# The further tiles of an expert in nested counted loops on TensorE, in the first layer of a mixture of experts

## The chip, the cores and the metric

One core of one Trainium2 chip runs the whole kernel. The metric is the time of one execution on the device, in microseconds. Three runs of the kernel before gave 1070.66, 1076.07 and 1081.16 us; their median is 1076.07 us. One more execution was profiled; it took 1072.85 us, and its profile spans 1071.3 us.

## The reference

Two layers over 256 latent tokens and 256 context tokens of width 1024, all in float32. Layer 0 mixes tokens with a Conformer convolution module, layer 1 with windowed attention; behind each mixer stands a mixture of experts (MoE). Layer 0's MoE serves all 512 tokens, layer 1's the 256 latent ones. There are 16 experts with an inner width of 512, and every token goes to two of them:

```python
def _grouped_moe(h, router_w, router_b, w_gate, w_up, w_down):
    gates = _route(h, router_w, router_b).astype(h.dtype)   # two experts of one group of four
    y = jnp.zeros_like(h)
    for e in range(N_EXPERTS):
        act = jax.nn.silu(h @ w_gate[e]) * (h @ w_up[e])
        y = y + gates[:, e:e + 1] * (act @ w_down[e])
    return y
```

The routing is known only when the router has run, so the number of tokens that an expert gets is data.

## The kernel before

The kernel is written per engine: five instruction streams with semaphores between them. The program calls the layers l=0 and l=1; the change is in l=0.

**Tiles and units.** The rows of an expert are packed into tiles of 64 (l=0) or 32 (l=1) rows (`TILES`, `MAXJ` = 8 tiles at most in both). A unit is one tile of one expert. Each expert has one unit at least, and the register `n` says how many further ones it has (loaded from `more` on line 1019). Half of the array's columns (l=0) or a quarter (l=1) hold one tile, so `GRP` is 2 or 4 and as many parts of the output run side by side.

**A unit on TensorE** (`unit`, line 993) is, in order: wait for this unit's transposed rows; `gate_up` (line 936: 16 matmuls in l=0, 32 in l=1, each of two records in the profile); `x_T`, the transposes (line 798) of the next unit's rows; in l=1 `spread` (line 975) for the unit before; the wait for `d_in` and `ht_ready`, and `down` (line 948) for the unit before, whose weights may be another expert's; the wait for `h_ready`; `h_T`, the transposes of this unit's activations; and the add to the counter `at_unit` (line 1014). VectorE and ScalarE copy, apply SiLU and multiply in between; the wait for `h_ready` is for a VectorE product (line 1383).

**An expert on TensorE** (`expert`, line 1016) is one unit whose `down` uses the slot of the expert before, and then `n` further units on its own slot. In l=1 these stand in two nested counted loops with an If in each (lines 1023 to 1028). In l=0 they stand in three bodies: one under `n > 0` (line 1030), one under `n > 1` (line 1032), and one in a counted loop under `n > 2` (lines 1034 to 1036). Expert 0 comes ahead of the loop over experts; the loop (line 1041) has five turns of three experts, 1 to 15, so the program holds four experts' code for each layer.

**The weights** are loaded by SyncE into a ring of three slots (`moe_weights`, line 371; `refill`, line 417). The gate and up weights of expert e are issued when those of expert e-1 have landed and TensorE has done the gate/up of all units of expert e-3; its down weights are issued when TensorE has done the down of those units. Each is 2 MB (line 374). Other engines walk over the units with their own loops (`units`, line 321) and do not depend on how TensorE's loops are written.

Of the kernel before, what the change touches and what calls it, by code (L numbers as in the profile page):

```python
# [40 lines left out]
TILES = (64, 32)  # L41
NTOK = (NT * P, NX * P)
MAXJ = tuple(n // t for n, t in zip(NTOK, TILES))
# [60 lines left out]
def backbone(nc, x, c, ctx_in, c_ctx, w_mod, b_mod, norm1_g, norm2_g, w_pw1, b_pw1, w_dw, b_dw, ln_g, ln_b,  # L104
# [9 lines left out]
    with es:  # L114
        def sb(name, shape, dt=FP32):
            return es.enter_context(nc.sbuf_tensor(name, shape, dt))
# [57 lines left out]
        slot = sb("slot", [P, 2, NT], I32)  # L174
# [619 lines left out]
        def _(pe):  # L794
# [99 lines left out]
            def keep_x(qs):  # L894
                for q in qs:
                    nc.tensor.matmul(acc[q][:, :].rearrange("p (t d) -> p t d", t=NX), ident, xr[:, 0:NX, q * GD:(q + 1) * GD], start=True, stop=False)
# [31 lines left out]
            def gate_up(l, slot):  # L928

                g = GRP[l]  # L930
                n = KD // g
                xt = XT[l].rearrange("p (j q t) -> p j q t", j=n, q=g)
                for q in range(g):
                    for j in range(n):
                        for h in range(g):
                            last = nc.tensor.matmul(bank[0][TILES[l] * h:TILES[l] * (h + 1), 0:2 * F // g].rearrange("p (u f) -> p u f", u=2), xt[:, j, q, :],  # L936
                                                    gu_w[slot][:, :, n * q + j, h * F // g:(h + 1) * F // g], start=(q + j == 0), stop=(q + j == g + n - 2))
                last.then_inc(gu_ps[l], 1)

            def down(l, slot):  # L940

                g = GRP[l]
                n = F // P // g
                ht = HT[l].rearrange("p (j q t) -> p j q t", j=n, q=g)
                for q in range(g):
                    for j in range(n):
                        for h in range(g):
                            last = nc.tensor.matmul(bank[2][TILES[l] * h:TILES[l] * (h + 1), 0:D // g], ht[:, j, q, :],  # L948
                                                    d_w[slot][:, n * q + j, h * D // g:(h + 1) * D // g], start=(q + j == 0), stop=(q + j == g + n - 2))
                last.then_inc(d_ps[l], 1)  # L950

            def x_T(l):
                n = KD // GRP[l]
                transposes(bank[4], [Xs[l][:, j * P:(j + 1) * P] for j in range(n)], xt_ps[l])

            def pick_rows(l, n):

                g, tile, nt = GRP[l], TILES[l], NTOK[l] // P
                for t in range(nt):
                    for q in range(g):  # L960
                        last = nc.tensor.matmul(bank[4][tile * q:tile * (q + 1), 0:D // g], pick[:, t * P + n * tile:t * P + (n + 1) * tile],  # L961
                                                h2[l][:, t, q * D // g:(q + 1) * D // g], start=(t == 0), stop=(t == nt - 1))
                last.then_inc(picked_ps, 1)

            def h_T(l):
                n = F // P // GRP[l]
                rows = H[l].rearrange("p (c j) -> p j c", j=n)
                transposes(bank[6], [rows[:, j, :] for j in range(n)], ht_ps[l])

            def spread(final=False):  # L970
                tile = TILES[1]
                for t in range(NX):
                    for q in range(GRP[1]):
                        grp = slice(tile * q, tile * (q + 1))
                        last = nc.tensor.matmul(acc[q][:, t * GD:(t + 1) * GD], Am[grp, t * P:(t + 1) * P], Ym[grp, :], start=False, stop=final and t == NX - 1)  # L975
                return last

            def moe(l):
                pe.wait_ge(routed, l + 1)
                pe.reg_mov(at_unit, 0)  # L980
                pe.wait_ge(pick_ready, l + 1)
                pick_rows(l, 0)
                if l == 1:
                    keep_x((0,))
                pe.wait_ge(x_ready[l], 1)
                x_T(l)
                if l == 1:
                    pe.wait_ge(diag_ready, 1)
                    nc.tensor.matmul(bank[2][:, :], ones, slot_diag, start=True, stop=True).then_inc(rows_ps, 1)
                    pe.wait_ge(diag_ready, 3)  # L990
                    nc.tensor.matmul(bank[6][:, :], ones, wt_diag, start=True, stop=True).then_inc(rows_ps, 1)

                def unit(slot, down_slot, down_use):
                    u = pe.snap(at_unit)
                    pe.wait_ge(xt_ready[l], u + 1)
                    gate_up(l, slot)
                    if down_use is None:
                        pick_rows(l, 1)
                    pe.wait_ge(x_ready[l], u + 2)
                    x_T(l)  # L1000
                    if down_use is not None:
                        if l == 1:
                            pe.wait_ge(y_ready_m[l], u)
                            pe.wait_ge(a_ready, u)
                            spread()
                        pe.wait_ge(d_in[down_slot], 16 * down_use)
                        pe.wait_ge(ht_ready[l], u)
                        pe.wait_ge(y_ready_m[l], u)
                        down(l, down_slot)
                    pe.wait_ge(h_ready[l], u + 1)  # L1010
                    if l == 1 and down_use is None:
                        pe.wait_ge(rows_copied, 2)
                    h_T(l)
                    pe.reg_add(at_unit, at_unit, 1)

                def expert(e, r, use, prev_use):

                    slot, prev_slot = RING[l][r % SLOTS], RING[l][(r - 1) % SLOTS]
                    n = pe.value_load(more[0:1, bass.ds(e, 1)], min_val=0, max_val=MAXJ[l] - 1)
                    pe.wait_ge(gu_in[slot], 32 * use)  # L1020
                    unit(slot, prev_slot, prev_use)
                    if TILES[l] == 32:
                        with pe.If(n > 0):
                            with pe.Fori(0, (MAXJ[l] + 1) // 3) as o:
                                with pe.If(o * 3 < n):
                                    with pe.Fori(0, 3) as j:
                                        with pe.If(o * 3 + j < n):
                                            unit(slot, slot, use)
                        return
                    with pe.If(n > 0):  # L1030
                        unit(slot, slot, use)
                        with pe.If(n > 1):
                            unit(slot, slot, use)
                            with pe.If(n > 2):
                                with pe.Fori(3, MAXJ[l]) as j:
                                    with pe.If(j < n + 1):
                                        unit(slot, slot, use)

                before = [USES[l][RING[l][r]] for r in range(SLOTS)]
                expert(0, 0, before[0] + 1, None)  # L1040
                with pe.Fori(0, (NE - 1) // SLOTS) as i:
                    for r in range(SLOTS):
                        new = (r + 1) % SLOTS
                        expert(i * SLOTS + (r + 1), r + 1, i + (before[new] + 1 + (r + 1) // SLOTS), i + (before[r] + 1))
                u = pe.snap(at_unit)
                last_slot = RING[l][(NE - 1) % SLOTS]
                if l == 1:
                    pe.wait_ge(y_ready_m[l], u)
                    pe.wait_ge(a_ready, u)
                    spread().then_inc(spread_ps, 1)  # L1050
                pe.wait_ge(d_in[last_slot], 16 * (USES[l][last_slot] + (NE - 1) // SLOTS + 1))
                pe.wait_ge(ht_ready[l], u)
                pe.wait_ge(y_ready_m[l], u)
                down(l, last_slot)
                if l == 0:
                    nc.tensor.transpose(bank[6][:, 0:P], ident, ident).then_inc(moe_done, 1)
                pe.wait_ge(y_ready_m[l], u + CREDIT)
                if l == 1:
                    pe.wait_ge(a_ready, u + CREDIT)
                    spread(True).then_inc(spread_ps, 1)  # L1060
# [477 lines left out]
```

## Time and profile before

| what | value |
|---|---|
| median of three runs | 1076.07 us |
| the profiled execution | 1072.85 us |
| its span | 1071.3 us |
| TensorE matmuls busy | 887.8 us, 83% |
| TensorE weight loads busy | 397.3 us, 37% |
| VectorE, ScalarE, GpSimd busy | 405.2, 232.1, 193.0 us |
| mean granted clock of TensorE | 0.914 |
| MoE of l=0, first gate/up to last down | about 312 to 591 us |
| MoE of l=1, first gate/up to last down | about 801 to 1060 us |

Times in a profile are microseconds from the start of the span. PE is TensorE's matmuls, PEld its weight loads; PEldq marks the sequencer of that stream, whose branches, register operations and waits are not counted as busy. SPq is SyncE as it issues DMAs. "Issue" as the releaser of an idle time means that the engine waited for nothing that the profile shows. The granted clock is 1.00 at 2.4 GHz and 0.50 at 1.2 GHz.

### The profile page before, as it was taken

What the parts mean: (1) busy time and instruction counts of PE and PEld (TensorE: products, weight loads), DVE (VectorE), ACT (ScalarE), POOL (GpSimd) and SP (SyncE); (2) the same over time, 40 slices, a digit from 0 to 9 for tenths busy, and PEclk for the clock granted to TensorE, in tenths of its full rate; (3) what the DMA queues carried; (4) which work ended last, traced back from release to release, by engine and by line L of the source; (5) the groups of instructions that cost most, each with busy time, mean ns of one, the idle gap of its engine ahead of it and who ended that gap; (6) DMA issues with size and microseconds to landing.
All of it is one profiled execution on the core that took longest, in us unless ns stands there. A gap on an engine that the chain in (4) does not pass through costs nothing.

```text
span 1071.3 us, 15117 instructions
## 1 busy us (share of the span) xinstructions
PE 887.8 (83%) x5759; PEld 397.3 (37%) x5760; DVE 405.2 (38%) x932; ACT 232.1 (22%) x468; POOL 193.0 (18%) x237
## 2 busy tenths in 40 slices
PE   3999999699668899999998199898878887547785
PEld 2533343234332233333332044465334443224442
DVE  2297888647431111112111234684432321111223
ACT  3153544422300000000000232485230000000001
POOL 0176776600030111111110500000011000000000
PEclk9899999889779899999999589999969997787988
DMA  9999675994749999768999814602387799999941
GB/s 360 346 373 423 259 329 211 360 413 191 287 187 369 422 420 421 262 236 353 396 422 447 302 50 177 236 1 70 141 339 272 285 383 409 408 408 409 407 197 40
DMA packets 67854, 321.90 MB, mean 300 GB/s; under 512 B 4975, under 2 KB 13215, under 8 KB 51294
## 3 DMA queue, kind: packets, MB, share of 16 engines
q1 hardware_dynamic: 54560, 278.41, 65.4%
q0 software_dynamic: 12736, 42.35, 10.4%
q8 instruction: 29, 0.48, 0.2%
q10 hardware_dynamic: 510, 0.51, 0.2%
q14 instruction: 19, 0.16, 0.0%
HBM read 299.15 MB, written 22.18 MB: 300 GB/s over the span
## 4 chain that ended last, share of the span: by engine, by line
PE 59%; DMA 22%; SPq 5%; DVE 5%; issue 4%; ACT 3%; POOL 1%; POOLq 0%; DVEq 0%; ACTq 0%
DMA W<-in_moe_w_up 19%; PE bank L936 16%; PE bank L890 8%; PE bank L853 8%; PE bank L948 7%; PE bank L1078 5%; SPq L346 4%; PE bank L869 2%; PE bank L798 2%; PE bank L1110 2%; DMA E<-in_w_mod 2%; PE bank L975 2%; PE bank L1127 2%; POOL P L505 1%; PE bank L961 1%
## 5 line engine op out<-in xcount | busy, mean ns | idle before, releaser
L936 PE MATMUL bank<-W,P 128*32 128x256 f32 (+1 forms) x2240 | 270.8, 500 | 70.0 <-DMA W<-in_moe_w_up 48.4
L936 PEld LDWEIGHTS bank<-W,P 128*32 128x32 f32 (+1 forms) x2240 | 105.7, 132 | 211.7 <-issue 187.3
L1364 DVE COPY P<-bank 128x256 f32<-128x256 f32 (+1 forms) x44 | 24.3, 552 | 321.6 <-PE bank L798 321.6
L948 PE MATMUL bank<-W,P 128*32 128x256 f32 (+1 forms) x1120 | 127.4, 453 | 0.6 <-DVE P L1392 0.6
L853 PE MATMUL bank<-W 128*128 128x512 f32 x256 | 114.8, 608 | 1.5 <-DVE W L1184 1.5
L505 POOL TENSOR_TENSOR P<-P,prod 128x512 f32<-128x512 f32 x80 | 101.8, 1272 | 53.0 <-ACT prod L634 42.6
L697 ACT ACTIVATE P<-bank 128x128 f32<-128x128 f32 (+1 forms) x46 | 15.1, 329 | 405.7 <-PE bank L936 405.6
L1219 DVE SCALAR_TENSOR_TENSOR bank<-vpad,par,bank 128x512 f32<-128x512 f32 x144 | 96.1, 748 | 0.0
L890 PE MATMUL bank<-W,P 128*128 128x512 f32 x192 | 85.6, 609 | 6.6 <-ACT P L650 5.9
L853 PEld LDWEIGHTS bank<-W 128*128 128x128 f32 x256 | 49.2, 194 | 66.5 <-issue 64.3
L948 PEld LDWEIGHTS bank<-W,P 128*32 128x32 f32 (+1 forms) x1120 | 46.2, 119 | 62.9 <-issue 50.7
L540 POOL DMA_DIRECT2D P<-xs_d x46 | 25.5, 556 | 218.9 <-DVE P L1374 196.2
L634 ACT ACTIVATE prod<-vpad,par 128x512 f32<-128x512 f32 x80 | 56.0, 719 | 34.8 <-POOL P L505 34.8
L544 POOL DMA_DIRECT2D xs_d<-E x42 | 22.3, 532 | 225.2 <-ACT E L703 224.1
L1078 PE MATMUL bank<-W,P 128*128 128x512 f32 x128 | 57.1, 605 | 1.7 <-ACT P L610 1.7
L890 PEld LDWEIGHTS bank<-W,P 128*128 128x128 f32 x192 | 37.4, 196 | 54.3 <-issue 51.8
L798 PE MATMUL bank<-small,P 128*128 128x128 f32 x210 | 45.2, 305 | 4.7 <-DVE P L1383 2.6
L798 PEld LDWEIGHTS bank<-small,P 128*128 128x128 f32 x210 | 25.2, 155 | 61.6 <-issue 53.6
L532 POOL DMA_INDIRECT xs_d<-P,slot x4 | 3.9, 987 | 182.4 <-DVE slot L1337 181.5
L1078 PEld LDWEIGHTS bank<-W,P 128*128 128x128 f32 x128 | 24.6, 195 | 31.6 <-issue 31.6
L1392 DVE COPY P<-bank 128x128 f32<-128x128 f32 (+1 forms) x46 | 16.1, 349 | 52.7 <-PE bank L798 52.7
L869 PE MATMUL bank<-W,cs 128*32 128x512 f32 x288 | 32.5, 594 | 0.4 <-DMA E<-in_w_mod 0.4
(256 smaller groups left out, 795.1 us busy)
## 6 DMA issues: line engine op xcount, KB each, us to landing
W<-in_moe_w_gate SPq DMA_DIRECT2D x32, 2048.0 KB, 10.5
W<-in_moe_w_up SPq DMA_DIRECT2D x32, 2048.0 KB, 15.2
W<-in_moe_w_down SPq DMA_DIRECT2D x32, 2048.0 KB, 17.5
W<-in_w_mod SPq DMA_DIRECT2D x16, 2048.0 KB, 11.7
W<-in_w_mod SPq DMA_DIRECT2D x12, 1024.0 KB, 15.8
xs_d<-prod POOLq DMA_DIRECT2D x1, 8704.0 KB, 44.1
W<-in_conv_w_pw SPq DMA_DIRECT2D x8, 1024.0 KB, 13.7
W<-in_attn_w_qkv SPq DMA_DIRECT2D x1, 6144.0 KB, 24.5
```

Of the source, the lines that this page charges most:

```text
L346: sp.dma_start(pw1[q][:, :, h, :], w_pw1[0].rearrange("(j p) n -> p j n", p=P)[:, :, h * D + q * 256:h * D + (q + 1) * 256]).then_inc(pw1_ ...
L505: nc.gpsimd.tensor_tensor(u[:, m, :], u[:, m, :], prod[:, n % PB, :], ALU.add).then_inc(prod_added, 1)
L540: pool.dma_start(X[l][b], xs_d[bass.ds(at, tile), :].rearrange("t (q c) -> (t q) c", q=g)).then_inc(x_landed[l][b], 16)
L634: nc.scalar.activation(to.rearrange("p (s t) -> p s t", s=2), vpad[:, m % 2, :, k:k + SEQ], ACT.Copy, scale=wdw[:, k, m:m + 1]).then_inc(p ...
L798: last = nc.tensor.transpose(dst[:, i * P:(i + 1) * P], src, ident)
L853: last = nc.tensor.matmul(bank[b][:, :], pw1[m // 2][:, j, half, m % 2 * P:(m % 2 + 1) * P], hT0[:, j, :], start=(n == 0), stop=(n == KD - 1))
L869: last = nc.tensor.matmul(bank[0][32 * g:32 * g + 32, :], c_wide[m][q], modk_w[m % 2][q][:, g * HALF:(g + 1) * HALF], start=(m == 0 and q ...
L890: last = nc.tensor.matmul(bank[2 * t + half][:, :], lhs[:, j, t * P:(t + 1) * P], rhs[:, j, half * HALF:(half + 1) * HALF], start=(j == 0) ...
L936: last = nc.tensor.matmul(bank[0][TILES[l] * h:TILES[l] * (h + 1), 0:2 * F // g].rearrange("p (u f) -> p u f", u=2), xt[:, j, q, :], gu_w[ ...
L948: last = nc.tensor.matmul(bank[2][TILES[l] * h:TILES[l] * (h + 1), 0:D // g], ht[:, j, q, :], d_w[slot][:, n * q + j, h * D // g:(h + 1) * ...
L1078: last = nc.tensor.matmul(bank[b][:, :], hT1[:, j, t * P:(t + 1) * P], wqkv[:, j, cols * HALF:(cols + 1) * HALF], start=(j == 0), stop=(j ...
L1219: conv.then(V_.scalar_tensor_tensor(to, tap, wdw[:, k, m:m + 1], to, ALU.mult, ALU.add))
```

## The change

In l=0 too, the further units of an expert are now taken in the nest of counted loops that l=1 has. One body stands in the program in place of three, for each of the four experts' codes. No other line changes, and no other engine's program.

```diff
                     unit(slot, prev_slot, prev_use)
-                    if TILES[l] == 32:
-                        with pe.If(n > 0):
-                            with pe.Fori(0, (MAXJ[l] + 1) // 3) as o:
-                                with pe.If(o * 3 < n):
-                                    with pe.Fori(0, 3) as j:
-                                        with pe.If(o * 3 + j < n):
-                                            unit(slot, slot, use)
-                        return
                     with pe.If(n > 0):
-                        unit(slot, slot, use)
-                        with pe.If(n > 1):
-                            unit(slot, slot, use)
-                            with pe.If(n > 2):
-                                with pe.Fori(3, MAXJ[l]) as j:
-                                    with pe.If(j < n + 1):
+                        with pe.Fori(0, (MAXJ[l] + 1) // 3) as o:
+                            with pe.If(o * 3 < n):
+                                with pe.Fori(0, 3) as j:
+                                    with pe.If(o * 3 + j < n):
                                         unit(slot, slot, use)
```

`(MAXJ[l] + 1) // 3` is 3 in both layers.

## Rows read from the trace of the kernel before

**Rows 1.** The page, its chain that ended last: shares by engine.

```profile
PE 59%; DMA 22%; SPq 5%; DVE 5%; issue 4%; ACT 3%; POOL 1%; POOLq 0%; DVEq 0%; ACTq 0%
```

**Rows 2.** Timeline of TensorE, l=0: start, duration, instructions, [idle before, releaser].

```profile
393.58 7.09 PE L936 MATMUL bank<-W,P 128*64 128x512 f32 x32
...
401.18 3.65 PE L948 MATMUL bank<-W,P 128*64 128x512 f32 x16
404.77 0.51 PE L798 MATMUL bank<-small,P 128*128 128x128 f32 x2
405.20 7.09 PE L936 MATMUL bank<-W,P 128*64 128x512 f32 x32
...
505.24 0.66 PE L798 MATMUL bank<-small,P 128*128 128x128 f32 x4
```

**Rows 3.** Chain of waits, and TensorE's timeline, at l=0's end.

```profile
488.21 17.59 DMA W<-in_moe_w_up
...
558.43 15.06 DMA W<-in_moe_w_up
...
573.61 8.78 PE L936 MATMUL bank<-W,P 128*64 128x512 f32 x32 [3.81 <-DMA W<-in_moe_w_up]
```

**Rows 4.** Timeline of SyncE: issues of gate weights.

```profile
377.90 0.37 SPq L374 DMA_DIRECT2D W<-in_moe_w_gate  x1
...
470.67 0.38 SPq L374 DMA_DIRECT2D W<-in_moe_w_gate  x1
...
505.98 0.37 SPq L374 DMA_DIRECT2D W<-in_moe_w_gate  x1
```

**Rows 5.** Lines 1030, 1032, 1034, whole span: count, ns min/median/max, first and last start.

```profile
L1030 PEldq COMPARE_BRANCH  x16: 84/216/5386, 325.4 to 584.7; - x16
L1032 PEldq COMPARE_BRANCH  x4: 79/150/230, 403.0 to 507.7; - x4
L1034 PEldq COMPARE_BRANCH  x2: 222/222/222, 437.9 to 472.8; - x2
```

**Rows 6.** Line 1025 (If in l=1's nest) and line 1041 (loop over experts).

```profile
L1025 PEldq COMPARE_BRANCH  x18: 77/214/221, 816.8 to 1054.2; - x18
L1041 PEldq COMPARE_BRANCH  x10: 76/208/240, 367.0 to 1054.8; - x10
```

**Rows 7.** Line 1014, the counter's add, in three short stretches.

```profile
L1014 PEldq ALU_OP  x1: 32/32/32, 402.9 to 402.9; - x1
L1014 PEldq ALU_OP  x1: 36/36/36, 1013.6 to 1013.6; - x1
L1014 PEldq ALU_OP  x1: 32/32/32, 854.4 to 854.4; - x1
```

**Rows 8.** Timeline of TensorE in l=1.

```profile
858.18 3.66 PE L936 MATMUL bank<-W,P 128*32 128x256 f32 x64 [2.09 <-issue]
...
1008.08 3.66 PE L936 MATMUL bank<-W,P 128*32 128x256 f32 x64
...
1018.18 5.01 PE L936 MATMUL bank<-W,P 128*32 128x256 f32 x64 [2.87 <-issue]
...
1055.16 1.24 PE L975 MATMUL bank<-E 32*128 32x256 f32 x8 [2.32 <-issue]
```

**Rows 9.** Windows: busy us by engine, then granted clock, DMA share, GB/s.

```profile
1055.20:1057.20 2.00, 2.00 (x20) 1.26 (x20) 0.05 (x1) 0.00 (x0) 0.00 (x0) 0.50 0.04 8
```

**Rows 10.** DMA queues, 300 to 372 us: TensorE's instruction queue, blocks, MB, share.

```profile
q8 instruction: 8, 0.13, 0.8%
```

**Rows 11.** First jumps of lines 1030 (l=0) and 1023 (l=1), by stretch.

```profile
L1030 PEldq COMPARE_BRANCH  x1: 1132/1132/1132, 349.8 to 349.8; - x1
L1030 PEldq COMPARE_BRANCH  x1: 5386/5386/5386, 361.4 to 361.4; - x1
L1023 PEldq COMPARE_BRANCH  x1: 629/629/629, 863.8 to 863.8; - x1
```

**Rows 12.** Timeline of TensorE behind the third jump.

```profile
368.27 9.14 PE L936 MATMUL bank<-W,P 128*64 128x512 f32 x32 [4.57 <-issue]
```

## The prediction

> **What bounds the kernel now.** I read the chain of waits first: TensorE holds 59% of it and DMA 22% [rows 1]. The edit touches only TensorE's instruction stream in the MoE stage of the first layer (l=0, tiles of 64 rows), so I went to the timeline of TensorE there. A steady unit is 32 gate/up matmul records, 4 transposes in a gap of 0.6 us, 16 down records and 2 transposes; the next unit starts 11.62 us after the one before, with no idle time [rows 2]. Every idle microsecond of TensorE there is therefore on the path, until the chain changes hands: from 488.21 on it is five weight loads one behind the other, each issued when the one before has landed, and TensorE waits 3.81 us for the last [rows 3]. The issues of SyncE show what feeds them [rows 4]: the gate load at 470.67 comes 17 us ahead of the first of the five and waited for TensorE's count of served units (the load before it had long landed), and the one at 505.98 had both causes nearly together: its predecessor landed at 488.21 + 17.59 = 505.8, and TensorE's 16th unit ended its gate/up at 505.24 [rows 2].
>
> The second layer's MoE (l=1, tiles of 32) already runs the nest of counted loops that the edit puts into l=0, with the same bounds, 3 and 3. So the trace prices both forms.
>
> **How often the code is run.** The three old conditionals were evaluated 16, 4 and 2 times [rows 5]: 4 of 16 experts have further tiles, two of them one (n=1), two of them two (n=2), and none went into the old inner loop. With the times of those branches the order is: experts 5 (n=1, left at 403.0), 6 (n=2, 437.9), 7 (n=2, 472.8), 9 (n=1, 507.7). Six further units, 22 in all. Experts 6 and 9 are the last of a turn of the outer loop of three experts.
>
> **Removed and added, step by step.**
>
> 1. *Leaving an expert without further tiles*: one taken branch before and after. Nothing changes but the distance jumped (step 4).
>
> 2. *Leaving an expert with n=1 or n=2.* Afterwards the sequencer must run the nest empty: both loop levels go on to count 3 and each pass evaluates an If. For n=1 that is 10 branches, 8 of them taken (214 ns the median [rows 6]); for n=2, 8 branches. Rows of l=1 give the whole price with value load and wait: from the counter's add at 1013.6 to the next unit's first matmul at 1018.18, 4.58 us (n=1); from 854.4 to 858.18, 3.78 us (n=2) [rows 7, 8]. The cover is the lead of the sequencer: in l=0 it passes the last wait at 402.9 while the down matmuls still run, and the next unit is due at 405.20, a lead of 2.30 us [rows 7, 2]. The old exit fits into it (no idle time). So the new exit moves the next unit by 4.58 - 2.30 = 2.28 us, and by 3.78 - 2.30 = 1.48 us. At experts 6 and 9 the turn of the outer loop, hidden before, comes on top: a branch of 0.21 us [rows 6] and two register steps, which I put at 0.1 together, 0.31 us. Sum: 2.28 + (1.48 + 0.31) + 1.48 + (2.28 + 0.31) = 8.1 us. Entering the loops costs nothing: l=1's further unit at 1008.08 starts without idle time. Bounds: below 0, if l=0 has more lead than this; above 4.58 and 3.78 each, lead lost wholly, 17.3 us with the two turns.
> The Trainium skill (Advanced Engine Details and Errata, Control Flow Timing) gives about 108 ns for a compare-and-branch. By that figure, an estimate, the exits would be some 0.8 and 0.6 us cheaper each and the sum 5.3 us; the rows say 214 ns for a taken one, so I stay with the rows.
>
> 3. *The clock after the idle time.* In l=1, after 2.87 us idle the gate/up took 5.01 (not 3.66) us; after 2.09 us it took 3.66; after 2.32 us the granted clock was 0.50, the lower level of 1.2 GHz [rows 8, 9]. The idle times to come are 2.2 us at expert 5 and 2.5 at expert 9, 1.7 and 1.4 at the others. I count a fall at 5 and 9, none at 6 and 7. A fall in l=0 costs 8.78 - 7.09 = 1.7 us [rows 3, 2]. So +3.4 us; bounds 0 and 4 falls, 6.8 us.
>
> 4. *Less code.* TensorE's instruction queue brought 8 blocks of 16 KB in 300 to 372 us, and none was needed again in the later turns [rows 10]. In that first turn each expert has n=0 and jumps over three bodies never run. A body is 32 + 4 + 16 + 2 = 54 matmul records [rows 2] and a weight load for each, so the jump is some 330 instructions. The second of these jumps took 1132 ns, the third 5386 [rows 11], against some 210 when warm. The third left TensorE idle for 4.57 us, and the next gate/up took 9.14 us [rows 12]: with the 0.08 us by which records overlap the unit started 4.65 us late, and its gate/up ended another 9.14 - 7.09 = 2.05 us late, 6.7 us in all. Afterwards the jump is over one body, some 120 instructions. The nearest row is l=1's cold jump over one body of 230 instructions: 629 ns [rows 11], which the lead covers. I take that value, so the 6.7 us go; the other end is 5386 ns, nothing gained. But the next unit needs weights that land at 377.90 [rows 4]: it can start at 378.0 in place of 368.27 + 9.14 + 4.53 = 381.94, so 3.9 us are gained, and TensorE now idles 2.7 us before it, which costs a fall of 1.7. Net -2.25 us.
>
> **The sum along both chains.** Displacement of TensorE: -2.25 after expert 4, +1.7 after expert 5, +3.5 after 6, +5.0 after 7. The load issued at 505.98 now waits for TensorE: 505.24 + 5.0 + 0.16 of issue = 510.4, 4.4 us later (its predecessor, held by the load at 470.67 + 3.5, has landed by 509.5). Expert 9's exit (2.59 + 1.7) brings the end of TensorE's next gate/up to 505.24 + 11.62 + 5.0 + 4.3 = 526.2; a load takes 15 to 18 us [rows 3], so the one issued at 510.4 lands at about 527: covered. So the last weights land 4.4 us later, at 578.0; TensorE alone would be there at 505.24 + 6 x 11.62 - 7.09 + 9.3 = 577.2, so it idles under 1 us and the last gate/up takes 7.09 instead of 8.78 us: -1.7. Result +2.7 us at the end of the stage, which passes through to the end: nothing in the code behind it changes. The profiled execution took 1072.85 us (span 1071.3 and 1.5 around it): 1075.6. It lies 3.2 us under the median of the runs, 1076.07, so the median becomes 1078.8, as a round figure 1079.
>
> **The rivals.**
>
> *A, forecast, +2.7 us* (0.40).
>
> *B, the cold jump stays* (0.22): another alignment or a fetch that starts only at the jump, 5.39 us as before. For it: in the old trace the second jump already waited and I can't see where blocks begin. Against it: l=1's 629 ns. TensorE's displacement is then 4.0 after expert 5, 5.8 after 6, 7.3 after 7; the late load moves by 6.7, less 1.7 at the end: +5.0, median 1081.1.
> The Trainium skill (Runtime: NRT & Kernel Launch, Instruction fetch mechanics) says that a taken branch whose target lies outside the current window of two pages forces a fetch before work goes on. By that rule the turns of the outer loop would miss each time, in both kernels; the trace disagrees, a turn takes 208 ns [rows 6].
>
> *C, the exits are cheap* (0.20): the clock never falls, or the lead in l=0 is longer than its rows show (the sequencer may run further ahead there, as a record lasts longer). For it: 2.2 us idle lies between a row that fell and one that did not. Without any fall the displacement is -3.9, -1.7, +0.1, +1.6, the late load moves by 1.0 and the stage ends within 1 us of before. With hidden exits it ends 3.9 us sooner, median 1072.2.
>
> *D, slower* (0.13): shorter code shifts everything TensorE runs later, l=1's loop too, to other block boundaries, and a jump like the one of 629 ns there becomes a full miss. Price of one: 5.39 - 0.21 and a fall of 1.7, 6.9 us, all of it on the path in l=1's first turn, as long as weight loads have not yet taken over the chain. With A one gives +9.6, two +16.5; with B one gives +11.9. It decides from two on, or one beside B: median 1088 to 1093. For it: such a miss is in the trace once, and nothing says that it is tied to its place. Against it: in all of l=1 none is there.
>
> *E, nothing of it is seen* (0.05): both sides at their small ends, under 1 us.
>
> **The numbers.** Likeliest: 1079. The runs of the kernel before spread by 10 us, so about 1% (10.8 us) is what can be told from no change. A to C give 1072 to 1081 for the median; with the last 3 us of spread on each side, and D with one miss, the range is 1070 to 1087. Slower by over 1% is most of D and a bit of B's upper bounds: 0.12. Faster by over 1% would take 11 us; the largest gain I find is 4: 0.05. Within 1%: 0.83.
>
> **What would show each step.** Step 2: behind experts 5, 6, 7 and 9 idle times "issue" of about 2.2, 1.7, 1.4 and 2.5 us before the gate/up, and inner If and loop branches on l=0's times. Step 3: gate/ups of about 8.8 us right behind the longer ones. Step 4: no branch over 1.2 us in the first turn, about half the instruction blocks, the fifth unit at about 363.6, the sixth held by its weights. The path: the gate load that was issued at 505.98, about 4.4 us later. A full miss in l=1 would mean D. I am wrong if the exits leave no idle time, or if loads shift while TensorE does not.

## The result and the profile after

The changed kernel took 1088.26 us, the median of four runs from 1085.65 to 1091.31; the kernel before took 1076.32 us beside it (four runs, 1070.66 to 1081.16). The ratio is 1.0138, with a 95% interval from 1.0103 to 1.0173: slower by over 1%. The forecast was 1079 us, and the range ended at 1087. The profiled execution of the changed kernel took 1085.65 us, its span is 1084.1, 12.8 more than before.

The trace is read by stages first. A stage runs from one gate/up of TensorE to another: **l=0** from the first to the 22nd gate/up of its MoE, **between** from there to the first gate/up of l=1's MoE, **first turn** from there to its ninth gate/up, **rest** from there to the end of the span. "Block" is the start of the fetch of one block of TensorE's instructions, against the first gate/up of l=1; it becomes important below. "Low" are the numbers of those gate/ups of l=0 that took 8.5 us or more in place of 7.09.

| kernel | l=0 | between | first turn | rest | span | block | low |
|---|---|---|---|---|---|---|---|
| before | 261.9 | 227.4 | 64.9 | 205.4 | 1071.3 | +3.0 | 2, 5, 22 |
| changed | 269.0 | 230.3 | 73.5 | 200.3 | 1084.1 | -0.4 | 2, 8, 17, 22 |
| before again (e11) | 261.9 | 230.6 | 64.7 | 205.7 | 1074.0 | +2.4 | 2, 5, 22 |
| changed again (e10) | 273.3 | 229.7 | 73.3 | 200.5 | 1089.7 | -0.1 | 2, 6, 8, 11, 17, 21 |
| e1 | 271.8 | 230.9 | 65.1 | 201.8 | 1081.3 | +2.6 | 6, 8, 17, 22 |
| e2 | 257.8 | 228.0 | 64.5 | 202.3 | 1064.0 | +2.3 | 2, 22 |
| e3 | 257.9 | 231.2 | 68.6 | 198.4 | 1068.2 | -5.9 | 2, 22 |
| e4 | 262.3 | 230.2 | 75.9 | 197.9 | 1076.9 | -0.3 | 2, 5, 22 |
| e5 | 259.3 | 226.7 | 64.6 | 201.9 | 1063.4 | +2.2 | 2, 21 |
| e6 | 261.8 | 230.4 | 64.5 | 198.8 | 1066.7 | +2.1 | 2, 5, 22 |
| e7 | 273.1 | 229.9 | 69.9 | 200.5 | 1086.6 | -0.1 | 2, 6, 8, 11, 17, 22 |
| e8 | 260.2 | 226.3 | 70.2 | 187.9 | 1056.7 | +0.2 | 2, 6, 21 |
| e9 | 257.7 | 228.0 | 60.3 | 192.3 | 1049.8 | +2.0 | 2, 22 |

So the changed kernel lost 7.1 us in l=0 and 8.6 in the first turn of l=1, and won 5.1 in the rest. The 2.9 us between are not the change's: the kernel before, profiled again, has 230.6 there too, as much as the changed one. The first gate/up of l=0 stands 0.8 us earlier (310.93 for 311.74), which the table does not show. The lines of TensorE in l=0's MoE that the stage turns on (start, duration, instructions, [idle before, releaser]):

```profile
326.15 8.78 PE L936 MATMUL bank<-W,P 128*64 128x512 f32 x32 [1.10 <-issue]
...
362.72 7.09 PE L936 MATMUL bank<-W,P 128*64 128x512 f32 x32
...
376.99 7.09 PE L936 MATMUL bank<-W,P 128*64 128x512 f32 x32 [2.58 <-DMA W<-in_moe_w_up]
...
402.48 8.69 PE L936 MATMUL bank<-W,P 128*64 128x512 f32 x32 [2.17 <-issue]
...
440.83 7.09 PE L936 MATMUL bank<-W,P 128*64 128x512 f32 x32 [1.79 <-issue]
...
514.64 8.78 PE L936 MATMUL bank<-W,P 128*64 128x512 f32 x32 [2.57 <-issue]
523.95 3.65 PE L948 MATMUL bank<-W,P 128*64 128x512 f32 x16
...
579.96 8.70 PE L936 MATMUL bank<-W,P 128*64 128x512 f32 x32 [3.81 <-DMA W<-in_moe_w_up]
```

The fifth unit starts at 362.72 with no idle time: the cold jump of [rows 12] is gone. The sixth waits for weights. Then come the exits of experts 5, 6 and 9 (expert 7's stands at 477.13, with 1.35 us idle and 7.09). The 523.95 line is the down behind expert 9's late gate/up, which is needed further below, and the 22nd gate/up still waits 3.81 us for weights and takes 8.70, as in [rows 3]. In the window view (first column the stretch, then busy us of each engine, granted clock, DMA share, GB/s) the gate/up behind expert 5 starts at the lower level, 1.2 GHz; some 13 us later the clock is at 2.4:

```profile
402.50:404.50 2.00, 2.00 (x6) 0.75 (x8) 0.00 (x0) 0.00 (x0) 0.25 (x1) 0.50 0.98 410
416.00:418.00 2.00, 2.00 (x12) 0.66 (x10) 0.25 (x1) 0.00 (x0) 1.05 (x2) 1.00 1.02 426
```

TensorE in l=1's first turn, where the kernel before ran its second gate/up from 8.16 us after the first, in one piece of 5.35 us, and had its ninth at 865.86:

```profile
810.27 3.66 PE L936 MATMUL bank<-W,P 128*32 128x256 f32 x64
813.75 1.05 PE L961 MATMUL bank<-P,sg 128*32 128x256 f32 x16
815.34 0.44 PE L798 MATMUL bank<-small,P 128*128 128x128 f32 x2 [0.55 <-DVE P L1359]
821.03 0.47 PE L798 MATMUL bank<-small,P 128*128 128x128 f32 x1 [5.25 <-DVE P L1373]
822.61 3.38 PE L936 MATMUL bank<-W,P 128*32 128x256 f32 x31 [1.10 <-issue]
827.46 2.10 PE L936 MATMUL bank<-W,P 128*32 128x256 f32 x33 [1.48 <-issue]
...
849.56 5.28 PE L936 MATMUL bank<-W,P 128*32 128x256 f32 x64 [2.11 <-issue]
...
883.79 3.66 PE L936 MATMUL bank<-W,P 128*32 128x256 f32 x64 [1.88 <-issue]
```

Four things are new. A wait of 5.25 us stands before the transposes of the first unit's activations, where the kernel before has 0.94. The second gate/up is in two pieces with 1.48 us of idle time inside. The fifth took 5.28 us behind 2.11 us of idle time; in the kernel before the fifth took 3.66 us behind 2.15 (at 834.55). And the ninth starts 1.88 us late, behind a branch of 2052 ns, the slowest of line 1022 (line, sequencer, count, ns min/median/max, first and last start, in 860 to 890 us):

```profile
L1022 PEldq COMPARE_BRANCH  x2: 218/1135/2052, 880.3 to 889.4; - x2
```

It answers to the 629 ns of [rows 11], behind which the ninth gate/up of the kernel before had 0.44 us of idle time.

### The profile page after: what moved, and what is told of

It is laid out like the page before. It is cut to its first block, busy times and chain, and to the rows that moved or that the text cites. A ratio compares the mean times of both kernels' runs of the same rounds, so it can differ in the third digit from the quotient of the medians.

```text
span 1084.1 us, 15216 instructions
## 1 busy us (share of the span) xinstructions
PE 890.2 (82%) x5759; PEld 399.2 (37%) x5760; DVE 405.2 (37%) x932; ACT 232.1 (21%) x468; POOL 193.1 (18%) x237
## 3 DMA queue, kind: packets, MB, share of 16 engines
q1 hardware_dynamic: 54560, 278.41, 64.6%
## 4 chain that ended last, share of the span: by engine, by line
PE 56%; DMA 24%; SPq 5%; DVE 5%; issue 4%; ACT 3%; POOL 2%; POOLq 0%; DVEq 0%; ACTq 0%
DMA W<-in_moe_w_up 21%; PE bank L936 15%; PE bank L890 8%; PE bank L853 8%; PE bank L948 7%; PE bank L1068 5%; SPq L346 4%; PE bank L869 2%; PE bank L798 2%; PE bank L1100 2%; PE bank L1117 2%; DMA E<-in_w_mod 2%; PE bank L975 2%; POOL P L505 1%; ACT W L760 1%
## 5 line engine op out<-in xcount | busy, mean ns | idle before, releaser
L544 POOL DMA_DIRECT2D xs_d<-E x42 | 22.2, 531 | 232.3 <-ACT E L703 231.2
```

## The experiments

All edits are against the changed kernel unless said otherwise. A padded kernel holds transposes under a condition that is never true (a counter of some 22 units being over 1000), behind l=0's MoE. They are never run; they only move the code behind them. Counted in the program, TensorE's stream has 7675 instructions before and 6799 after, 876 fewer, so everything behind l=0's MoE stands 876 instructions earlier. The Trainium skill (Runtime: NRT & Kernel Launch, Instruction fetch mechanics) says that instructions are fetched in blocks of 16 KiB, 256 instructions; the profile's row of TensorE's instruction queue (blocks, MB, share) agrees on the 16 KiB, with 0.41 MB in 25 blocks in the changed kernel:

```profile
q8 instruction: 25, 0.41, 0.2%
```

The pads were chosen so that the code of l=1 stands at the same place within its blocks as in the kernel before (e1, e2, e5, e6, e9), or as in the changed one (e3, e4).

This holds only roughly. The count takes the labels of branches, which stand in the compiled file, as instructions. Counted without them, the code of l=1 stands 10 instructions earlier than in the kernel before in e1, and later by 14 in e2 and e9, 6 in e5 and 10 in e6; against the changed kernel, modulo 256, it stands 6 later in e4 and 22 later in e3. The traces agree with this second count. The last block fetched ahead of the one in the table came 37.3 us ahead of l=1's first gate/up in the kernel before (37.5 in e11), 35.4 in e1, 37.9 in e5, 39.6 in e6, 40.5 in e2 and 40.4 in e9; it came 58.0 us ahead in the changed kernel, 58.3 in e4 and 61.3 in e3: the later in its blocks the code stands, the earlier the fetch. So "old places" and "new places" mean places within 14 instructions, and within 22 for e3.

### e1: the change with the old places

```diff
+                    with pe.If(pe.snap(at_unit) > 1000):
+                        for _ in range(436):
+                            nc.tensor.transpose(bank[6][:, 0:P], ident, ident)
```

> The changed kernel with 436 transposes that are never executed (872 instructions under a condition that is never true, passed once by one jump) behind l=0's last down matmuls, so that every later TensorE instruction stands at the same place of its 256-instruction block as in the kernel before. Main theory: the slowdown has two parts, the exits of the nest in l=0 (the stage was 7 us longer in the profile) and the new place of l=1's code in the blocks (a 2.05 us branch, a 2.1 us hole inside a gate/up, and a clock fall behind them, 5 us). It expects no branch over 0.7 us in l=1, no hole inside a gate/up, and about 1.006 to 1.008 times the kernel before. Rival 1, places don't matter and all of it follows from the exits: 1.011 to 1.014, as the changed kernel. Rival 2, the exits are swallowed by the weight loads and all of it is places: 1.000.

Measured: 1083.65 us, ratio 1.0085 [1.0054, 1.0116]. The first turn of l=1 is back at 65.1 us, with the second gate/up in one piece of 5.35 us and 0.94 us before the transposes; l=0 keeps its loss. So the 8.6 us of the first turn belong to the places of the code, and the nest's own cost is what remains. It was a little more than the 1.006 to 1.008 expected, with an interval that takes these in. In the profiled execution the sixth gate/up of l=0 fell to the lower clock as well, behind a weight wait of 4.49 us:

```profile
377.94 9.37 PE L936 MATMUL bank<-W,P 128*64 128x512 f32 x32 [4.49 <-DMA W<-in_moe_w_up]
```

### e2: one loop with the register as its bound, old places

```diff
-                        with pe.Fori(0, (MAXJ[l] + 1) // 3) as o:
-                            with pe.If(o * 3 < n):
-                                with pe.Fori(0, 3) as j:
-                                    with pe.If(o * 3 + j < n):
-                                        unit(slot, slot, use)
+                        if l == 0:
+                            with pe.Fori(0, n):
+                                unit(slot, slot, use)
+                        else:
+                            ...     # the nest, as it was; and a pad of 464
```

> One body in one counted loop to n in l=0 (three branches at most at the exit, no empty passes), and the padding that puts all later code at the places of the kernel before. Main theory: the exits cost nothing, the cold jump of 5.39 us is gone, so the stage gets 4 to 5 us shorter and nothing is lost later: 0.995 to 0.997 times the kernel before. Rival 1 (exits alone): 0.995 to 0.997 too, since no empty passes are left. Rival 2 (places alone): 1.000, and 0.5 us either way in l=0.

Measured: 1068.97 us, ratio 0.9964 [0.9937, 0.9991]. It has one body and no nest to leave. From the sixth unit's weight wait on, TensorE's gate/ups have no idle time before them until the weight waits near the end, and l=0 takes 257.8 us: 14.0 less than e1, and 11.2 less than the changed kernel. The edits differ in the exits alone, but 2.3 of the 14.0 us are the fall of e1's sixth gate/up (9.37 for 7.09), ahead of any exit; in the changed kernel's profile and in e2's it did not fall, so 11.2 is what the exits cost there. The groups of gate/up by line, l=0's MoE, in e1 and then in e2 (busy us, mean ns | idle before, by releaser), show the exits' idle time as "issue", 8.9 us in e1 against 1.1 in e2:

```profile
L936 PE MATMUL bank<-W,P 128*64 128x512 f32 x704 | 163.3, 618 | 19.8 <-DMA W<-in_moe_w_up 10.0 <-issue 8.9 <-DVE P L1355 0.9
```

```profile
L936 PE MATMUL bank<-W,P 128*64 128x512 f32 x704 | 159.3, 606 | 10.1 <-DMA W<-in_moe_w_up 8.2 <-issue 1.1 <-DVE P L1359 0.8
```

### e5: one counted loop of three with an If

```diff
+                            with pe.Fori(0, 3) as j:
+                                with pe.If(j < n):
+                                    unit(slot, slot, use)
```

in l=0, in place of the nest, with a pad of 454. It serves at most three further units of an expert, which is all that occurs here.

> In l=0 one body in a single counted loop of three passes with an If (the outer loop left out, so experts with over three further tiles would not be served; no expert has them here), padded by 454 dead transposes so that all later code stands as in the kernel before. It keeps the empty inner passes and drops the empty outer ones. Main theory, exits priced by their empty passes less the sequencer's lead of 2.3 us: an exit with n=1 takes 4.58 - 1.7 = 2.9 us and shows 0.6 us, with n=2 it takes 2.1 us and shows nothing; no clock fall behind them; stage 259 to 260 us (257.8 with a loop to n, 271.8 with the nest in the padded kernel), 0.996 to 0.999 times the kernel before. Rival, any loop with an If stalls TensorE by some fixed 1.5 to 2.5 us at its exit: stage 264 to 268 us and 1.001 to 1.005.

Measured: 1066.63 us, ratio 0.9947 [0.9907, 0.9987]; l=0 took 259.3 us, in the range expected, and the time lies a little under its range (0.996 to 0.999). It is the dose between e1 and e2. The exit still counts to three, but once and not twice, and the idle time behind experts 5 and 9 shrinks to 0.47 and 0.85 us, without a fall of the clock:

```profile
400.56 7.09 PE L936 MATMUL bank<-W,P 128*64 128x512 f32 x32 [0.47 <-issue]
...
506.25 7.09 PE L936 MATMUL bank<-W,P 128*64 128x512 f32 x32 [0.85 <-issue]
```

### e6: the long jump put back

e2 with

```diff
                             with pe.Fori(0, n):
                                 unit(slot, slot, use)
+                            with pe.If(pe.snap(at_unit) > 1000):
+                                for _ in range(114):
+                                    nc.tensor.transpose(bank[6][:, 0:P], ident, ident)
```

inside the condition n > 0, in l=0, and the pad behind the MoE cut to 2.

> The single loop to n in l=0 with 114 dead transposes (228 instructions under a condition never true) behind it in each of the four experts' codes, so that the jump of an expert without further tiles is as long as in the kernel before (350 instructions), and all later code stands as there. Main theory (step 4 of the prediction): the miss of about 5.4 us at the third cold jump comes back, TensorE idles 4 to 5 us there, and the gain of 4 us in l=0 is gone: stage 261 to 263 us, 0.999 to 1.001 times the kernel before. Rival, the 5.4 us had to do with the three bodies' own content or the exits and not with the jump's length: no branch over 1.2 us, stage 258 us, 0.996.

Measured: 1068.92 us, ratio 0.9984 [0.9947, 1.0021]; l=0 took 261.8 us, 4.0 more than e2. The jump over the first turn's bodies is as long again as in the kernel before, with nothing to run in it, and the third one misses as [rows 11] had it:

```profile
L1022 PEldq COMPARE_BRANCH  x1: 5562/5562/5562, 360.9 to 360.9; - x1
```

The gate/up behind it had 4.75 us of idle time and took 8.78. So never-run code between the jump and its target makes the miss, whatever it holds, and without it l=0 is 4.0 us shorter. Length and place are not told apart here: the added code also moves l=0's code behind it to other places in its blocks.

### e4: the kernel before at the new places

Against the kernel before: a pad of 72.

> The kernel before, l=0's three bodies untouched, with 72 dead transposes behind l=0, which put all later code at the places that it has in the changed kernel. Main theory: l=0 as before, l=1's first turn 5 us longer: 1.003 to 1.006 times the kernel before, and the 2 us branch and the hole appear there. Rival 1: 1.000. Rival 2: 1.010 to 1.014.

Measured: 1080.62 us, ratio 1.0047 [1.0023, 1.0071]. Nothing that is run differs from the kernel before but one branch, and the first turn of l=1 went from 64.9 to 75.9 us. The wait, the hole and the slow branch are all there:

```profile
814.30 0.47 PE L798 MATMUL bank<-small,P 128*128 128x128 f32 x1 [5.63 <-DVE P L1386]
815.86 3.63 PE L936 MATMUL bank<-W,P 128*32 128x256 f32 x28 [1.09 <-issue]
820.45 4.48 PE L936 MATMUL bank<-W,P 128*32 128x256 f32 x36 [0.95 <-issue]
```

```profile
L1023 PEldq COMPARE_BRANCH  x16: 77/208/1749, 814.4 to 1051.3; - x16
```

The two halves add up: e1 says +0.85% for the nest at old places, e4 +0.47% for new places without the nest, together +1.3%, and the change measured +1.38%.

### e3: the one loop at the new places

e2 with a pad of 26 in place of 464.

> The same single loop, padded by 26 dead transposes only, which puts all later code at the places that it has in the changed kernel. Main theory: -4 us in l=0 and +5 us in l=1: 1.000 to 1.002 times the kernel before, with a branch of about 2 us and a hole inside a gate/up in l=1's first turn. Rival 1: 0.995 to 0.997, no different from the kernel with full padding. Rival 2: 1.010 to 1.014, as the changed kernel.

Measured: 1069.49 us, ratio 0.9974 [0.9944, 1.0005], less than expected. The hole in the second gate/up came (2.32 us of idle time, between 20 and 44 of its matmul records) and so did a branch of 1072 ns, but not the 5 us wait: the first turn took 68.6 us. That miss was useful. It says that the wait and the hole have different causes, and the table's column "block" separates them: here the block was fetched 5.9 us before the first gate/up of l=1. The 22 instructions by which e3 misses the changed kernel's places are a likely reason for the earlier fetch; no run varies them alone.

### e7: l=1's next weights behind its first rows

```diff
                     last = at[(r + SLOTS - 1) % SLOTS]
+                    if l == 1 and r == 0:
+                        sp.wait_ge(x_landed[1][PICKED], 16)
```

on SyncE, ahead of the first refill of the ring in l=1 (later lines stand two lines lower in its rows).

> The changed kernel, all of TensorE's code in its place, with one wait more on SyncE: in l=1 the first refill (the gate weights of expert 3) waits until the rows of the third unit have landed. Theory: in the changed kernel a 16 KB instruction block is fetched while l=1's scatter lands, the scatter ends 1.3 us later, GpSimd issues the row loads behind 4 MB of weights, and the second unit starts about 4 us late (11.0 us from the first to the second gate/up, 8.1 in the kernel before). With the wait the row loads go first: from the first to the second gate/up about 9.4 us, the weights 2 to 3 us later where TensorE hides it, 2 to 3 us gained on the changed kernel: 1.009 to 1.012 times the kernel before. Rival, the late rows are only another sign of the late place in the code and something else sets the second unit's start: no gain, 1.012 to 1.016.

Measured: 1083.01 us, ratio 1.0095 [1.0062, 1.0127]. The wait before the transposes fell from 5.25 to 1.78 us, and the first turn from 73.5 to 69.9. In the changed kernel the row loads of GpSimd are issued behind the gate weights, and VectorE waits for rows, which took 6.1 us from issue to landing, 2.4 in the kernel before. This is its timeline of all engines:

```profile
814.21 0.38 SPq L374 DMA_DIRECT2D W<-in_moe_w_gate  x1
814.37 2.22 POOL L540 DMA_DIRECT2D P<-xs_d  x4 [5.83 <-issue]
...
820.48 0.29 DVE L1364 COPY P<-P 128x256 f32<-128x256 f32 x1 [4.25 <-DMA P<-xs_d]
```

and this e7's, where the weights go out when the rows have landed:

```profile
820.59 2.22 POOL L542 DMA_DIRECT2D P<-xs_d  x4 [6.17 <-issue]
...
822.93 0.29 DVE L1366 COPY P<-P 128x256 f32<-128x256 f32 x1 [0.77 <-DMA P<-xs_d]
...
823.15 0.38 SPq L374 DMA_DIRECT2D W<-in_moe_w_gate  x1
```

The kernel before issued the rows first by itself, a microsecond ahead of the gate weights, and its VectorE had no such wait:

```profile
803.96 1.70 POOL L540 DMA_DIRECT2D P<-xs_d  x3 [4.54 <-issue]
...
804.95 0.38 SPq L374 DMA_DIRECT2D W<-in_moe_w_gate  x1
```

That the order of rows and weights makes the wait is shown by e7. Why GpSimd is later with the rows is the next step: its idle time ahead of them ("issue" in the view, in the code the wait for the scatter of l=1's rows to land) is 4.54 us before and 5.83 after. Over all 13 profiles it is 4.5 to 4.7 us in the eight whose block lies at +2.0 us or later, or at -5.9, and 5.8 to 6.2 us in the five whose block lies between -0.4 and +0.2, in the tail of that scatter. The instruction queue of the changed kernel in the window 809.5:810.5, around its first gate/up at 810.27 (blocks, MB, share):

```profile
q8 instruction: 1, 0.02, 6.0%
```

So the fetch of a block and the late scatter go together in every profile. That the one delays the other is argued, not shown: no run moved the fetch alone, without moving the code.

### e8 and e9: the one loop in both layers

```diff
-                        with pe.Fori(0, (MAXJ[l] + 1) // 3) as o:
-                            with pe.If(o * 3 < n):
-                                with pe.Fori(0, 3) as j:
-                                    with pe.If(o * 3 + j < n):
-                                        unit(slot, slot, use)
+                        with pe.Fori(0, n):
+                            unit(slot, slot, use)
```

e8 has no pad; e9 has one of 464 and so the old places.

> One body in one counted loop to n in both layers, no padding. Theory: l=1's exits lose their empty passes too: about 1.7 us at experts 1 and 2, 2.5 us and a clock fall of 1.7 us at experts 12 to 15, of which the loads of 15.7 us per expert hide a part at the end: 10 to 15 us less than with the single loop in l=0 alone, 0.983 to 0.990 times the kernel before; 3 to 5 us more if the new places bring back a hole or the late rows. Rival, the loads of l=1 hide it: 0.994 to 0.998.

> The single counted loop to n in both layers, with 464 dead transposes behind l=0 so that the code from there to l=1's loop over experts stands as in the kernel before. Without the padding this kernel took 0.985 times the kernel before, but an instruction block was fetched in the tail of l=1's scatter (0.2 us behind the first gate/up): the rows came late (13.1 us from the first to the second gate/up in place of 8.2), and a branch took 4.6 us in the first turn. Theory: with the places of before the block comes 2 to 3 us behind the first gate/up, the second follows after 8.1 to 8.3 us, the long branch is gone, 5 to 9 us less: 0.977 to 0.982. Rival, the times of those two holes are given back in the weight loads that follow: 0.984 to 0.987.

Measured: e8 1057.03 us, ratio 0.9851 [0.9781, 0.9922]; e9 1053.48 us, ratio 0.9808 [0.9777, 0.9839]. e9 beats both kernels. It saves 4.2 us in l=0, 4.6 in l=1's first turn and 13.1 in the rest, where the old nest in l=1 was left empty again and again. Its slowest branch of line 1022 takes 438 ns. In e8, with nothing but the place of the code in the way, the same line has one of 4637 ns, and the wait before the transposes is back:

```profile
L1022 PEldq COMPARE_BRANCH  x32: 68/208/4637, 325.8 to 1032.7; - x32
```

```profile
810.08 0.48 PE L798 MATMUL bank<-small,P 128*128 128x128 f32 x1 [5.96 <-DVE P L1370]
```

### e10 and e11: both kernels again

> The changed kernel once more, beside the same runs of the kernel before. Theory: its parts add up, 1.0085 for the exits (padded kernel) and 1.0047 for the places (shifted kernel before): 1.010 to 1.016 again, and the second profile shows the same holes at the same steps: l=0's stage 268 to 272 us, 11 to 13 us from the first to the second gate/up of l=1, a branch of about 2 us there. Rival, the profile looked at was a rare one: stage under 266 us or no late rows.

> The kernel before, for a second profile. Theory: l=0's stage within 1 us of 261.9, the third cold jump at 5 to 6 us again, 8.1 to 8.3 us from the first to the second gate/up of l=1; where the two profiles differ in the rest is what clock and loads do by themselves.

Measured: the changed kernel 1089.3 us, ratio 1.0125 [1.0092, 1.0157]; the kernel before 1070.5 us, ratio 0.998 [0.9951, 1.0009] to its other runs. The first turn of l=1 repeats in both (73.3 and 64.7 us), and so does the third cold jump in the kernel before, with 5681 ns. What does not repeat is the clock in l=0 of the changed kernel, whose stage took 273.3 us, just above the 268 to 272 expected. The idle times before the sixth unit and behind the four exits are the same to 0.01 us, but the gate/ups behind the weight wait and behind expert 6 fell this time:

```profile
379.60 8.78 PE L936 MATMUL bank<-W,P 128*64 128x512 f32 x32 [2.58 <-DMA W<-in_moe_w_up]
...
406.78 8.78 PE L936 MATMUL bank<-W,P 128*64 128x512 f32 x32 [2.16 <-issue]
...
445.22 8.78 PE L936 MATMUL bank<-W,P 128*64 128x512 f32 x32 [1.80 <-issue]
...
483.23 7.09 PE L936 MATMUL bank<-W,P 128*64 128x512 f32 x32 [1.35 <-issue]
```

2.58 us of idle time was followed by 7.09 us in one execution and 8.78 in the other, 1.80 by 7.09 and by 8.78. That is 3.4 of the 4.3 us between the two executions' l=0 stages.

## Why the prediction was wrong

**Steps 1 and 2 held.** Forecast were idle times of about 2.2, 1.7, 1.4 and 2.5 us behind experts 5, 6, 7 and 9; measured were 2.17, 1.79, 1.35 and 2.57, 7.9 us in all, as "issue". The Trainium skill's 108 ns for a compare-and-branch (Advanced Engine Details and Errata, Control Flow Timing) would have made the sum 5.3 us, an estimate; the rows with 214 ns decide, and the medians of the nest's own branches, over both layers, are 208 and 214 ns after the change too. The changed kernel against e2 shows that the exits and what follows from them cost 11.2 us of l=0 (e1 against e2: 14.0, with the fall at the sixth unit).

**Step 3 held in what it said of experts 5 and 9** (8.69 and 8.78 us), but its bound "none at 6 and 7" was one draw of several: in the second profile expert 6's fell too. The fall at the sixth unit, which step 4 counted as certain, came in e10, e1, e7 and e8, not in the first profile nor in e2. The price of a fall was 1.6 to 1.7 us behind the exits, as forecast, and 2.3 at e1's sixth unit; their number varies from execution to execution.

**Step 4 held, but for that fall.** Four blocks were fetched in 300 to 372 us in place of eight, no branch of line 1022 took over 250 ns there, the fifth unit started at 362.72 and the sixth was held by its weights. The gain over the cold jump, 3.9 us at the start of the sixth unit before any fall, is measured at the end of the stage as 4.0 (e6 less e2). The Trainium skill (Runtime: NRT & Kernel Launch, Instruction fetch mechanics) says that a taken branch to a target outside the current window of two pages forces a fetch before work goes on. The third jump of e6 agrees: in its 5562 ns from 360.9 a block was fetched, at 363.9. A turn of the outer loop, 208 ns [rows 6], does not agree.

**The first step that failed is the sum along both chains.** It said +2.7 us at the end of l=0; the profiles say +7.1 and +11.4. TensorE's displacement was close to it (the fall at the sixth unit apart). The load issued at 505.98 before [rows 4] went out at 508.34, 3.2 us later against the start of the stage, where 4.4 were forecast; the fall at the sixth unit that did not come is 1.7 less. It left as its predecessor landed (508.2), 0.7 us behind the end of TensorE's gate/up, and that predecessor had gone out behind a down load (at 489.90). The failure comes one load further on: the wait that the sum called "covered". I let the next gate load wait for its predecessor's landing and for TensorE's gate/up, and called it covered. But SyncE's queue is in order, and ahead of that gate load stands the down load of the expert before, which waits for a `down` of TensorE. SyncE in the changed kernel:

```profile
508.34 0.37 SPq L374 DMA_DIRECT2D W<-in_moe_w_gate  x1
...
527.64 0.37 SPq L374 DMA_DIRECT2D W<-in_moe_w_down  x1
529.15 0.37 SPq L374 DMA_DIRECT2D W<-in_moe_w_gate  x1
```

The down matmuls start at 523.95 in the timeline above and last 3.65 us, to 527.6: they stand inside the unit that expert 9's exit and the low clock have just delayed by 4.3 us, and the down load goes out as they end. In the kernel before the two loads went out 6.5 and 6.4 us sooner:

```profile
521.14 0.37 SPq L374 DMA_DIRECT2D W<-in_moe_w_down  x1
522.77 0.37 SPq L374 DMA_DIRECT2D W<-in_moe_w_gate  x1
```

So the late loads moved by 6.4 us, 7.2 against the start of the stage, which is the stage's 7.1. An estimate from these rows: the load ahead had landed by 524.9 and TensorE's gate/up had ended at 523.4, so without the down load in between the gate load would have gone out about 525.0, some 4 us sooner. Since weights moved as far as TensorE did, the wait of 3.81 us and the fall before the last unit stayed, and the gain of 1.7 us forecast there did not come. The code of `refill` had that wait for `d_ps` in it; I read the chain of gate/up loads as if the down loads had a queue of their own. The chain of waits of the kernel before shows the same wait, one step ahead of the 488.21 at which the prediction began to read:

```profile
482.64 3.61 PE bank L948 x16
...
486.26 0.37 SPq L374
```

**The second step that failed** is "nothing in the code behind it changes". It is true of the instructions and not of where they stand. Rival D had the mechanism, at 0.13, and needed two full misses in l=1 to decide. What came is +8.6 us from smaller things: +4.2 us from the row loads that fell behind the weight loads, which no rival had (e7 gave 3.6 of the first turn back); +1.6 from the hole inside the second gate/up (822.61 to 829.56, 6.95 us in place of 5.35); +1.6 from the clock of the fifth (5.28 for 3.66); +1.4 from the branch of 2052 ns (1.88 us idle for 0.44), where D counted 5390. e1 (places restored) and e4 (places alone) show that all of it comes from the places. The rest of l=1 gave 5.1 us back. 1.6 of that is weight wait before the 11th unit: idle time of 3.66 us in place of 5.23, since the loads there were less late than TensorE. Some 3.3 us are clock: the 23rd gate/up, the last spread but one and the last down took 5.35, 2.09 and 2.58 us before, 3.66, 1.15 and 1.93 after, behind nearly the same idle times.

**The numbers.** With l=0 at +7.1 the median would have been about 1083, inside the range; with the first turn's 8.6 less the 5.1 given back it is about 1087, near the 1088.26 measured. Rival D with one miss beside forecast A gave +9.6, close to it in size. But no full miss in l=1 came, so that nearness is luck, and its chance of 0.13 took a shift of the code for a rare way of going wrong. The five kernels whose l=1 code does not stand at the old places (the changed one, e3, e4, e7, e8) all have a slower first turn than their like with the old places, by 4.1 to 11.0 us.

## What to carry to other kernels

Where loops are written by hand for an engine with a long instruction stream, the time to leave a loop empty counts like work: count the branches from the last useful instruction to the next one, and compare them with the sequencer's lead. A single loop whose bound is the register leaves at once, and was the best form here (0.9808). When a program gets longer or shorter, the code behind the edit lies differently in its instruction blocks: before a difference of 1% is put down to the edit, a never-run pad that restores the old places tells the two apart (count the instructions without branch labels, and compare the times of the block fetches). And when following a late load, walk the issuing queue in program order, with the loads of other tensors in between.

## What the runs showed of the hardware

- A jump ahead over code not yet fetched cost 5.4 to 5.9 us where it was the third over 330 to 350 instructions (at 361 us of the kernel before, and in e4, e6, e11), 0.2 us over one body of some 120 in l=0 (changed kernel). In l=1 the slowest jump over one body cost 0.4 us in e9 and 4.6 in e8, which differ in the code's place alone.
- TensorE can stop inside a gate/up while code that is simply next is fetched and weights are being loaded: 0.95 to 2.32 us (e4, changed kernel, e3). In all five profiles with such a hole (e7 and e10 too) it went on 2.3 to 2.5 us after the fetch of a block had begun. That the fetch is the cause is read from these times.
- A load of 128 KB that is issued along with 4 MB of weights can take 4 us longer than just ahead of them: rows issued 0.16 us behind the gate load landed after 6.1 us and let VectorE wait 4.25 us; in the kernel before, 1 us ahead of it, they landed after 2.4 us and VectorE had no such wait.
- Nearly the same idle time of TensorE was followed by either clock level: 1.80 and 2.58 us in the two executions of the changed kernel, 2.15 and 2.11 us at l=1's fifth gate/up (before and changed). After 1.35 us or less, in the exits of l=0, no gate/up fell; but the second gate/up of l=0 fell after 0.80 to 1.29 us in 12 of 13 profiles, so the idle time just before does not decide alone.
- Open stay why a block's fetch goes with a scatter that lands 1.3 us later, and what decides the clock at idle times between 1.8 and 2.6 us.
